# ConvFFN up projection on TensorE: 64-column and 32-column products side by side in a round, against rounds of one width

## The chip, the cores and the metric

The kernel runs on all 8 cores of one Trainium2 chip, one program, no traffic between cores. Each core computes 64 of the 512 tokens. The metric is the device time in microseconds of the slowest core; lower is better. Engines are named as in the profile: PE is TensorE (PEld its weight loads), DVE VectorE, ACT ScalarE, POOL GpSimd, SP the queue that issues the weight transfers.

## The reference

One decoder layer: a token mixing part (sparse attention, a state space branch, gated linear attention, merged and projected) and then a ConvFFN. The change lies in the ConvFFN alone:

```python
def causal_dwconv(x, w, b):
    T = x.shape[1]
    xp = jnp.pad(x, ((0, 0), (CONV_W - 1, 0), (0, 0)))
    return sum(w[j] * xp[:, j:j + T] for j in range(CONV_W)) + b

def conv_ffn(h, w_up, conv_w, conv_b, w_down):
    u = causal_dwconv(h @ w_up, conv_w, conv_b)
    g, val = jnp.split(u, 2, axis=-1)
    return (jax.nn.gelu(g, approximate=True) * val) @ w_down
```

`h` is 512 x 1024, `w_up` 1024 x 5632, `w_down` 2816 x 1024, everything float32. The convolution reaches two tokens back (CONV_W is 3), so a core needs `h @ w_up` for its own 64 tokens and for the two tokens before them. Those are the "halo".

## The kernel before

Everything up to the FFN input leaves `h2` in SBUF: 8 slices of 128 channels (`k` runs over them in two halves of 4), each with 128 tokens, of which the last 64 are the core's own.

**The up projection** (`up_half`) makes the tokens the stationary operand and streams the weights. Weights come in panels of 1 MB (128 partitions x 4 channel slices x 512 columns), from a ring of 13 places that SP fills in a fixed order; a place is free once `up_used` has counted the half that read it. The 5632 columns are taken in 6 units: five of 2 x 512 columns (`s` is 0 or 1) and one of 2 x 256. A unit has two halves (channel slices 0 to 3, then 4 to 7). In a half, for each slice `k` and each `s`, two products are made with the same moving operand `w[s][:, k]`:

- *own*: stationary 64 tokens, so 64 columns of the array, output in partitions 64 s to 64 s + 63 of `own_bank(u)`. It takes columns 64 s to 64 s + 63 of the array.
- *halo*: stationary 32 tokens (the 32 before the own ones; the last two are needed), output in 32 partitions of `halo_bank(u)`, beginning at `at`. It takes the 32 columns of the array that begin at `at`.

The contraction is over all 128 rows in both. The loop goes over pairs of slices, `kk` being 0 or 2: four own products (two slices, two `s`), then four halo products. Products of the even and the odd slice of a pair land in different 32-partition groups of the halo bank and are summed later by `halo_sum`. A float32 product stands in the trace as two records of load and matmul, one behind the other in the same columns; products in different columns run at the same time. We call a *slot* the time of one such record, a *group* what stands under one value of `kk`, and a *run* what stands in a row with one width (64, 32 or 128 columns).

**Around it.** ACT copies both banks of a finished unit to SBUF (`up_copy`, signal `up_copied`). After each half from unit 1 on, PE turns two blocks of the previous unit (`turn_step`: two transposes through `ident` and two products with `halo_sum`, 128 columns wide). DVE then convolves (`conv`), ACT takes the GELU, DVE multiplies (`gated_product`, into `ff`). After the last unit PE makes the down projection from `ff` (own tokens alone, 64 columns wide, two column halves side by side) and a short tail writes the output. The order on every engine is the order in which the code is written; nothing reorders it by a planner.

For unit 0 PE waits slice by slice for `h2`: DVE writes slices 0 to 3 (L1418, signal `h2_first`), ACT slices 4 to 7 (L940, signal `h2_part`).

`mm` (L1469) is the helper that issues nearly every matmul; most rows of the trace bear its line. In names of the trace, `ring`, `highs`, `r`, `r_kv`, `h_hi` and `h_lo` on the input side are the regions that hold the panels of a half (and `r` the region of `h2` too).

Of the kernel before, what the change touches and what calls it, by code (L numbers as in the profile page):

```python
# [10 lines left out]
ALU = mybir.AluOpType  # L11
# [5 lines left out]
P = 128  # L17
# [3 lines left out]
OWN = T // CORES  # L21
# [31 lines left out]
def count_up(parts):  # L53

    at, n = {}, 0
    for name, uses in parts:
        at[name] = n
        n += uses
    return at
# [62 lines left out]
def high_slot(p):  # L122
# [4 lines left out]
               for i, p in enumerate(SPLIT)}  # L127
# [7 lines left out]
FOLDS, GROUPS, GW = 8, 4, 32  # L135
# [3 lines left out]
ACC = count_up([("x", NK), ("u", NB), ("iqT", 2), ("k", NB),  # L139
                ("v", NT), ("q", 1), ("qT", 1), ("gk", 2), ("gq", 1), ("gqT", 1),  # L140
                ("gv", NT), ("gr", 1), ("gl0", 1), ("kt", 2), ("gl1", 1), ("gatt", 2), ("gl2", 1), ("kv", 4),
# [24 lines left out]
def s_use(h):  # L166

    return SIDE["att"] + max(2 * h - 1, 0)
# [20 lines left out]
def build_program(nc):  # L189
# [19 lines left out]
    with ctx:  # L209
        def sb(name, shape, dt=F32):  # L210
            return ctx.enter_context(nc.sbuf_tensor(name, shape, dt))

        def sem(name):
            return ctx.enter_context(nc.semaphore(name))
# [4 lines left out]
        def tiles(region, n):  # L219
            return region.rearrange("p (a t) -> p a t", a=n)  # L220
# [23 lines left out]
        ident = sb("ident", [P, P])  # L244
# [3 lines left out]
        halo_sum = sb("halo_sum", [P, 2, 2])  # L248
# [79 lines left out]
        x1, h2n, h2 = r2[:, 2048:3072], r2[:, 3072:4096], tiles(r2[:, 0:1024], NK)  # L328
# [8 lines left out]
        front_used, up_used, down_used = sem("front_used"), sem("up_used"), sem("down_used")  # L337
# [9 lines left out]
        consts, cpair_ready, w2_moved, w2_ready = sem("consts"), sem("cpair_ready"), sem("w2_moved"), sem("w2_ready")  # L347
# [21 lines left out]
        m_top, h2_first, h2_part = sem("m_top"), sem("h2_first"), sem("h2_part")  # L369
# [22 lines left out]
        def own_bank(u):  # L392
            return bank[(ACC["out"] + 2 * (u % 2)) % 4]

        def halo_bank(u):
            return bank[(ACC["out"] + 2 * (u % 2) + 1) % 4]
# [14 lines left out]
        def acc_copied(eng, n):  # L411
            eng.wait_ge(acc_out[n % 4], n // 4 + 1)
# [37 lines left out]
        def panel(p, width):  # L450
            return panel_at(p).rearrange("p (k n) -> p k n", n=width)

        def panel_parts(p, width):

            return [v.rearrange("p (k n) -> p k n", n=width) for v in (high_at(p), low_at(p))]

        def panel_here(eng, p):
            eng.wait_ge(panel_in[slot(p)], 16 * (LOADED[p] + 1))
# [52 lines left out]
        def _(pool):  # L511
# [14 lines left out]
            pool.memset(chunkmask[0:GC, GC:P], 0.0).then_inc(consts, 1)  # L526
            pool.wait_ge(consts, 6)
            pool.tensor_copy(wide[:, :], wide_f).then_inc(consts, 1)
            ends = ident.ap().rearrange("p (s q c) -> p s q c", s=2, q=2)[:, :, :, 30:32]
            pool.tensor_tensor(halo_sum[:, :, :], ends[:, :, 0], ends[:, :, 1], ALU.add).then_inc(consts, 1)  # L530


            pool.wait_ge(c_here, 16)
# [437 lines left out]
        def _(dve):  # L971
# [469 lines left out]
            def gated_product(t):  # L1441
                dve.wait_ge(gelu_out, t + 1)
                k = [k for _, _, k in step_blocks(t)]
                tt_(ff[:, k[0]:k[1] + 1:k[1] - k[0]], gel[:, t % 2], cb[:, t % 2, 2:4], ALU.mult).then_inc(ff_ready, 1)
# [22 lines left out]
        def _(pe):  # L1467
            def mm(dst, w, moving, start, stop, signal=None, **kw):
                ins = pe.matmul(dst, w, moving, start=start, stop=stop, **kw)  # L1469
                if signal is not None:  # L1470
                    ins.then_inc(signal, 1)
# [222 lines left out]
            for b in range(GP // GROUPS):  # L1694
                for cc in range(2):
                    for at in range(GROUPS):
# [3 lines left out]
                           skip_group_check=True)  # L1700
# [62 lines left out]
            for half in range(2):  # L1763
                panel_split(pe, PAN["gkq"] + half)
                w = panel_parts(PAN["gkq"] + half, BW)
                for a in range(3):
# [3 lines left out]
                    for k in range(4):  # L1770
                        for i, (wp, hp) in enumerate(PARTS):
                            start, end = half == k == i == 0, half == 1 and k == 3 and i == 2
                            signal = acc_done if end else front_used if half == 0 and a == 2 and k == 3 and i == 2 else None
# [96 lines left out]
            for i in range(HA + 2):  # L1870
                if i < HA:
                    n, half = s_use(i), slice(DH * (i % 2), DH * (i % 2) + DH)
# [60 lines left out]
            def up_half(u, half):  # L1933


                if u < 2 and half == 0:
                    for i in range(2):
                        acc_copied(pe, ACC["out"] + 2 * u + i)
                elif half == 0:
                    pe.wait_ge(up_copied, 2 * u - 2)  # L1940
                whole = u < UNITS - 1
                width = BW if whole else BW // 2
                for j in range(2 * u, 2 * u + 1 + whole):
                    panel_here(pe, UP + 2 * j + half)
                w = [panel(UP + 4 * u + 2 * s + half, BW) if whole else
                     panel(UP + 4 * u + half, BW)[:, :, width * s:width * s + width] for s in range(2)]
                for kk in range(0, 4, 2):
                    for k in (kk, kk + 1):
                        if u == 0:
                            if 4 * half + k in (3, 7):  # L1950
                                acc_copied(pe, ACC["h2T"] + half)
                            else:
                                pe.wait_ge((h2_first, h2_part)[half], k + 1)
                        for s in range(2):
                            mm(own_bank(u)[OWN * s:OWN * s + OWN, 0:width], h2[:, 4 * half + k, P - OWN:P], w[s][:, k],
                               half == k == 0, half == 1 and k == 3, skip_group_check=True)
                    for s in range(2):
                        for k in (kk, kk + 1):
                            at = GW * (2 * s + k - kk)
                            mm(halo_bank(u)[at:at + GW, 0:width], h2[:, 4 * half + k, P - OWN - GW:P - OWN], w[s][:, k],  # L1960
                               half == kk == 0, half == 1 and kk == 2, up_used if s and k == 3 else None,
                               skip_group_check=True)

            def turn_step(t):

# [13 lines left out]
            for u in range(UNITS):  # L1979
                for half in range(2):  # L1980
                    up_half(u, half)
                    if u:
                        turn_step(2 * u - 2 + half)

            slow_copied(pe, SLOW["gates"] + 2)
            for j in range(NF // 2):
                panel_here(pe, DOWN + j)
                pe.wait_ge(ff_ready, min(2 * (j // 2) + 2, 11))
                for kk in range(2):
                    for c in range(2):  # L1990
                        mm(slow[OWN * c:OWN * c + OWN, :], ff[:, 2 * j + kk], panel(DOWN + j, D)[:, kk, BW * c:BW * c + BW],
                           j == kk == 0, j == NF // 2 - 1 and kk == 1, down_used if kk and c else None,
                           skip_group_check=True)
# [82 lines left out]
```

## Time and profile before

| | |
|---|---|
| median of 3 runs | 487.65 us (486.57 to 494.52) |
| profiled execution, own time | 490.28 us |
| its span, slowest core (core 6) | 488.5 us |
| spans of the other cores | 477.1 to 486.2 us |
| mean granted TensorE clock, core 6 | 0.918 of full |
| PE busy, share of the span | 86% |
| DVE, ACT, POOL busy | 49%, 35%, 23% |
| up projection on core 6 | from 387.9 to 462.3 us |
| down projection and tail | from there to 488.5 us |

All rows below are of core 6, the slowest. Times are microseconds from the start of the span. A granted clock of 1.00 is 2.4 GHz, 0.50 is 1.2 GHz; 0.81 occurs as well. "Busy" of PE is the time covered by at least one matmul, whether it fills the array or a part of it.

### The profile page before, as it was taken

How to read it: one execution, taken by the hardware profiler on the slowest of the kernel's cores; microseconds unless marked ns; L12 is line 12 of the kernel's file. 1: busy time of each engine (PE TensorE's matmuls, PEld its weight loads, DVE VectorE, ACT ScalarE, POOL GpSimd, SP SyncE). 2: the span in 40 equal slices, each digit the busy share in tenths (PEclk: the TensorE clock that was granted, in tenths of full speed). 3: DMA queues.
4: the chain of work that ended last, by engine and by line, in shares of the span. 5: the costliest groups of instructions: out<-in, count | busy, mean ns of one | idle time of the engine just before them, and what ended most of it. 6: DMA issues, size and time to landing. Idle time of an engine off the chain costs nothing.

```text
span 488.5 us, 5773 instructions; the slowest of 8 cores (477.1 to 488.5 us)
## 1 busy us (share of the span) xinstructions
PE 421.1 (86%) x2204; PEld 237.4 (49%) x2204; DVE 237.0 (49%) x570; ACT 173.0 (35%) x257; POOL 110.5 (23%) x116
## 2 busy tenths in 40 slices
PE   0649999958989976999987999999869599999995
PEld 0415667835666725776532454547547222333431
DVE  2799833994499958010131131135793402444631
ACT  6640444402440122352336236566715311111210
POOL 3690089550100007330220000003654000000000
PEclk9957998996989997979998899999988798999999
DMA  8996543693342685332399999555487999999800
GB/s 246 331 344 233 172 174 99 247 210 135 146 113 87 174 248 181 112 123 111 138 297 333 346 343 322 199 178 209 172 284 266 320 346 361 342 329 323 292 0 21
DMA packets 16715, 108.80 MB, mean 223 GB/s; under 512 B 2128, under 2 KB 2272, under 8 KB 4400
## 3 DMA queue, kind: packets, MB, share of 16 engines
q1 hardware_dynamic: 14560, 103.03, 62.7%
q0 software_dynamic: 1536, 4.48, 3.3%
q10 hardware_dynamic: 592, 0.94, 0.7%
q8 instruction: 17, 0.28, 0.2%
q14 instruction: 10, 0.08, 0.1%
HBM read 106.60 MB, written 1.57 MB: 221 GB/s over the span
## 4 chain that ended last, share of the span: by engine, by line
PE 65%; DVE 15%; DMA 11%; issue 4%; ACT 3%; SPq 1%; ACTq 0%; DVEq 0%
PE bank L1469 61%; DMA h_lo<-panels 5%; DMA ring<-panels 4%; PE bank L1584 2%; DVE ring_r L486 2%; DMA r<-x 1%; DVE r_tmp L978 1%; DVE h_lo_r L1104 1%; PE bank L1974 1%; DVE r_tmp L976 1%; DVE r_tmp L977 1%; DVE r_tmp L979 1%; ACT highs_r L630 1%; DVE r_kv L1102 1%; SPq L503 1%
## 5 line engine op out<-in xcount | busy, mean ns | idle before, releaser
L1469 PE MATMUL bank<-h_hi_r,highs_r 128*128 128x512 f32 x80 | 36.0, 450 | 13.5 <-DVE ring_r L486 8.0
L486 POOL TENSOR_TENSOR ring_r<-ring,highs_r 128x2048 fp32r<-128x2048 f32 x5 | 22.7, 4556 | 95.0 <-ACT highs_r L630 95.0
L1469 PE MATMUL bank<-ring,r_s 128*128 128x512 f32 x80 | 36.4, 604 | 4.3 <-DMA ring<-panels 3.8
L1469 PE MATMUL bank<-ring,r 128*64 128x512 f32 (+3 forms) x136 | 39.8, 573 | 0.0
L1430 DVE TENSOR_SCALAR r_s<-bank,cols_sb 128x64 f32<-128x64 f32 x44 | 12.1, 337 | 46.1 <-PE bank L1469 46.0
L1469 PE MATMUL bank<-h_hi_r,ring_r 128*128 128x512 f32 x80 | 34.4, 430 | 0.0
L1469 PE MATMUL bank<-h_lo_r,highs_r 128*128 128x512 f32 x80 | 34.4, 430 | 0.0
L630 ACT ACTIVATE highs_r<-ring 128x2048 fp32r<-128x2048 f32 x13 | 24.8, 1908 | 20.4 <-DMA ring<-panels 11.8
L1469 PE MATMUL bank<-highs_r,h_hi_r 128*128 128x512 f32 (+1 forms) x72 | 29.8, 413 | 0.0
L1469 PE MATMUL bank<-highs,r 128*64 128x512 f32 (+1 forms) x80 | 28.9, 636 | 0.0
L1469 PE MATMUL bank<-highs_r,h_lo_r 128*128 128x512 f32 (+1 forms) x72 | 28.2, 392 | 0.0
L1469 PE MATMUL bank<-ring_r,h_hi_r 128*128 128x512 f32 (+1 forms) x72 | 28.2, 392 | 0.0
L1469 PEld LDWEIGHTS bank<-h_hi_r,highs_r 128*128 128x128 f32 x80 | 17.0, 212 | 21.9 <-issue 9.4
L1469 PEld LDWEIGHTS bank<-ring,r_s 128*128 128x128 f32 x80 | 14.7, 190 | 25.1 <-issue 18.0
L1469 PE MATMUL bank<-ring,cpad 128*32 128x512 f32 x160 | 22.2, 639 | 4.7 <-DMA ring<-panels 4.5
L630 ACT ACTIVATE r<-bank 128x512 f32<-128x512 f32 (+1 forms) x26 | 14.6, 589 | 32.7 <-PE bank L1469 30.2
L1584 PE MATMUL bank<-ident,r 128*128 128x128 f32 x44 | 8.3, 367 | 20.4 <-DVE r L1030 14.9
L1324 DVE CUSTOM_DVE_ANT_0 r_tmp<-bank,mb 128x512 f32<-128x512 f32 x8 | 5.5, 690 | 39.8 <-PE bank L1469 39.8
L630 ACT ACTIVATE gemv<-bank 128x512 f32<-128x512 f32 x12 | 7.2, 597 | 49.1 <-PE bank L1469 40.3
L1469 PE MATMUL bank<-h_hi,r 128*64 128x512 f32 (+1 forms) x80 | 22.6, 645 | 0.0
L1469 PE MATMUL bank<-h_lo,r 128*64 128x512 f32 (+1 forms) x80 | 21.5, 622 | 0.0
L1469 PE MATMUL bank<-r 64*64 64x128 f32 (+5 forms) x136 | 20.8, 401 | 0.0
(395 smaller groups left out, 873.0 us busy)
## 6 DMA issues: line engine op xcount, KB each, us to landing
ring<-panels SPq DMA_DIRECT2D x58, 1024.0 KB, 9.0
h_hi<-panels SPq DMA_DIRECT2D x12, 1024.0 KB, 10.0
h_lo<-panels SPq DMA_DIRECT2D x12, 1024.0 KB, 9.8
r<-panels SPq DMA_DIRECT2D x6, 1024.0 KB, 12.2
highs<-panels SPq DMA_DIRECT2D x6, 1024.0 KB, 9.1
r<-x SPq DMA_DIRECT2D x4, 512.0 KB, 8.0
r_kv<-panels SPq DMA_DIRECT2D x2, 1024.0 KB, 13.6
u_dram<-r_u POOLq DMA_DIRECT2D x1, 1024.0 KB, 4.9
```

Of the source, the lines that this page charges most:

```text
L486: eng.tensor_tensor(low_at(p), panel_at(p), high_at(p).bitcast(F32), ALU.subtract).then_inc(signal, 1)
L503: sp.dma_start(panel_at(p), panels[p]).then_inc(panel_in[slot(p)], 16)
L630: act.activation(dst, src, ACT.Copy, scale=scale).then_inc(signal, 1)
L976: st.do(tt_(t[0], ar, br, ALU.mult))
L977: st.do(tt_(t[1], ai, bi, ALU.mult))
L978: st.do(tt_(t[2], ar, bi, ALU.mult))
L979: st.do(tt_(t[3], ai, br, ALU.mult))
L1102: ts(hT[:, k], hT[:, k], pre[:, k:k + 1], mod[:, k:k + 1], ALU.mult, ALU.add).then_inc(h_whole, 1)
L1324: dve.tensor_tensor_reduce(logit[:, i % 2], side(n)[:, :], mb, -(DH ** -0.5), 3.0e38, ALU.add, ALU.min, amax[:, i:i + 1]).then_inc(side_ou ...
L1430: ts(cb[:, t % 2, r], turned(t)[:, b, s, 2:2 + OWN], col("conv_w", 2 * 2 * NF + ch), col("conv_b", ch), ALU.mult, ALU.add).then_inc(conv_0, 1)
L1469: ins = pe.matmul(dst, w, moving, start=start, stop=stop, **kw)
L1584: ins = pe.transpose(acc(n)[0:size, P * i:P * i + P], src[:, size * i:size * i + size], ident[:, :])
```

## The change

Inside a group the order of the sixteen-record sequence is new. Before: own(kk, s 0), own(kk, s 1), own(kk+1, s 0), own(kk+1, s 1), then the four halo products. After: own(kk, 0), halo(kk) for both `s`, own(kk, 1), halo(kk+1) for both `s`, own(kk+1, 0), own(kk+1, 1). The halo products of the even slice now take columns 64 to 127 (beside own(kk, 0) in columns 0 to 63), those of the odd slice columns 0 to 63 (beside own(kk, 1) in 64 to 127). `halo_sum` is built for the new arrangement of the halo bank (slice parity outside, `s` inside). The signal `up_used` moves to the last own product of a half. In unit 0 both slices of a pair are awaited ahead of the first product of the pair.

```diff
-            ends = ident.ap().rearrange("p (s q c) -> p s q c", s=2, q=2)[:, :, :, 30:32]
-            pool.tensor_tensor(halo_sum[:, :, :], ends[:, :, 0], ends[:, :, 1], ALU.add).then_inc(consts, 1)
+            ends = ident.ap().rearrange("p (q s c) -> p q s c", q=2, s=2)[:, :, :, 30:32]
+            pool.tensor_tensor(halo_sum[:, :, :], ends[:, 0], ends[:, 1], ALU.add).then_inc(consts, 1)
...
-                for kk in range(0, 4, 2):
-                    for k in (kk, kk + 1):
-                        if u == 0:
-                            if 4 * half + k in (3, 7):
-                                acc_copied(pe, ACC["h2T"] + half)
-                            else:
-                                pe.wait_ge((h2_first, h2_part)[half], k + 1)
-                        for s in range(2):
-                            mm(own_bank(u)[OWN * s:OWN * s + OWN, 0:width], h2[:, 4 * half + k, P - OWN:P], w[s][:, k],
-                               half == k == 0, half == 1 and k == 3, skip_group_check=True)
+
+                def own(k, s, signal=None):
+                    mm(own_bank(u)[OWN * s:OWN * s + OWN, 0:width], h2[:, 4 * half + k, P - OWN:P], w[s][:, k],
+                       half == k == 0, half == 1 and k == 3, signal, skip_group_check=True)
+
+                def halo(k):
                     for s in range(2):
-                        for k in (kk, kk + 1):
-                            at = GW * (2 * s + k - kk)
-                            mm(halo_bank(u)[at:at + GW, 0:width], h2[:, 4 * half + k, P - OWN - GW:P - OWN], w[s][:, k],
-                               half == kk == 0, half == 1 and kk == 2, up_used if s and k == 3 else None,
-                               skip_group_check=True)
+                        at = GW * (2 * (1 - k % 2) + s)
+                        mm(halo_bank(u)[at:at + GW, 0:width], h2[:, 4 * half + k, P - OWN - GW:P - OWN], w[s][:, k],
+                           half == 0 and k < 2, half == 1 and k >= 2, skip_group_check=True)
+
+                for kk in (0, 2):
+                    for k in (kk, kk + 1) if u == 0 else ():
+                        if k == 3:
+                            acc_copied(pe, ACC["h2T"] + half)
+                        else:
+                            pe.wait_ge((h2_first, h2_part)[half], k + 1)
+                    own(kk, 0)
+                    halo(kk)
+                    own(kk, 1)
+                    halo(kk + 1)
+                    own(kk + 1, 0)
+                    own(kk + 1, 1, up_used if kk else None)
```

PE's order in one group of unit 1 (its first half, first group; `highs` is the panel of s 0, `ring` that of s 1, `r2` holds `h2`, bank0 is the own bank and bank1 the halo bank). Before:

```order
L1469 MATMUL bank0<-highs,r2 64x512
L1469 MATMUL bank0<-ring,r2 64x512
L1469 MATMUL bank0<-highs,r2 64x512
L1469 MATMUL bank0<-ring,r2 64x512
L1469 MATMUL bank1<-highs,r2 32x512 x2
L1469 MATMUL bank1<-ring,r2 32x512 x2
```

The same group after:

```order
L1469 MATMUL bank0<-highs,r2 64x512
L1469 MATMUL bank1<-highs,r2 32x512
L1469 MATMUL bank1<-ring,r2 32x512
L1469 MATMUL bank0<-ring,r2 64x512
L1469 MATMUL bank1<-highs,r2 32x512
L1469 MATMUL bank1<-ring,r2 32x512
L1469 MATMUL bank0<-highs,r2 64x512
L1469 MATMUL bank0<-ring,r2 64x512
```

The eight products are the same; the width changes twice in a group before (64 to 32 and back to 64 or 128), four times after.

PE's order at the start of unit 0, with its waits. Before:

```order
L1469 MATMUL bank2<-h_hi,r2 64x512 [waits panel_in5,panel_in4,h2_first,acc_out3,acc_out2]
L1469 MATMUL bank2<-h_hi,r2 64x512
L1469 MATMUL bank2<-h_hi,r2 64x512 [waits h2_first]
L1469 MATMUL bank2<-h_hi,r2 64x512
L1469 MATMUL bank3<-h_hi,r2 32x512 x4
```

After:

```order
L1469 MATMUL bank2<-h_hi,r2 64x512 [waits panel_in5,h2_first,panel_in4,acc_out3,acc_out2]
L1469 MATMUL bank3<-h_hi,r2 32x512 x2
L1469 MATMUL bank2<-h_hi,r2 64x512
L1469 MATMUL bank3<-h_hi,r2 32x512 x2
L1469 MATMUL bank2<-h_hi,r2 64x512 x2
```

The wait for the second slice stands ahead of the first product now. On DVE, ACT and SP the order is the same.

## Rows read from the trace of the kernel before

**Rows 1.** Chain that ended last, in order: start, us, engine and line.

```profile
387.94 20.47 PE bank L1469 x96
...
454.57 3.29 PE bank L1469 x34
...
464.77 17.44 PE bank L1469 x82
```

**Rows 2.** Windows of core 6: columns as in the first line.

```profile
core 6: us, PE busy (x) PEld busy (x) DVE busy (x) ACT busy (x) POOL busy (x), PEclk, DMA share, GB/s
387.87:401.44 13.57, 13.57 (x65) 2.91 (x65) 0.96 (x5) 1.50 (x4) 0.00 (x0) 0.84 1.01 347
401.44:408.34 6.90, 6.90 (x36) 1.41 (x32) 0.00 (x0) 2.46 (x3) 0.00 (x0) 0.81 0.99 348
416.20:422.60 6.40, 6.40 (x41) 1.94 (x39) 2.93 (x13) 1.02 (x3) 0.00 (x0) 1.00 0.97 358
462.30:482.20 19.90, 19.90 (x95) 6.80 (x94) 6.08 (x27) 2.31 (x5) 0.00 (x0) 1.00 0.01 3
```

**Rows 3.** Timeline of PE, one group: start us, us, what.

```profile
416.26 0.64 PE L1469 MATMUL bank<-r 128*64 128x512 f32 x1
416.26 0.64 PE L1469 MATMUL bank<-ring,r 128*64 128x512 f32 x1
416.74 0.59 PE L1469 MATMUL bank<-r 128*64 128x512 f32 x1
...
417.17 0.59 PE L1469 MATMUL bank<-r 128*64 128x512 f32 x1
...
417.60 0.59 PE L1469 MATMUL bank<-ring,r 128*64 128x512 f32 x1
418.13 0.62 PE L1469 MATMUL bank<-r 128*32 128x512 f32 x2
...
418.58 0.60 PE L1469 MATMUL bank<-r 128*32 128x512 f32 x2
418.59 0.60 PE L1469 MATMUL bank<-ring,r 128*32 128x512 f32 x2
419.12 0.64 PE L1469 MATMUL bank<-r 128*64 128x512 f32 x1
...
421.46 0.60 PE L1469 MATMUL bank<-ring,r 128*32 128x512 f32 x2
```

**Rows 4.** Timeline of the weight loads, same half.

```profile
416.31 0.14 PEld L1469 LDWEIGHTS bank<-r 128*64 128x64 f32 x1
...
418.12 0.11 PEld L1469 LDWEIGHTS bank<-r 128*32 128x32 f32 x2 [0.81 <-issue]
...
419.12 0.13 PEld L1469 LDWEIGHTS bank<-r 128*64 128x64 f32 x1 [0.84 <-issue]
...
421.98 0.14 PEld L1974 LDWEIGHTS bank<-ident,r 128*128 128x128 f32 x1 [0.84 <-issue]
...
422.65 0.13 PEld L1469 LDWEIGHTS bank<-r 128*64 128x64 f32 x1
```

**Rows 5.** Timelines of unit 5, 256 columns: weight loads, then the turn behind the half.

```profile
454.62 0.63 PEld L1469 LDWEIGHTS bank<-ring,r 128*64 128x64 f32 x8
455.63 0.16 PEld L1469 LDWEIGHTS bank<-ring,r 128*32 128x32 f32 x8 [0.39 <-issue]
456.20 0.41 PEld L1469 LDWEIGHTS bank<-ring,r 128*64 128x64 f32 x6 [0.41 <-issue]
...
457.79 0.33 PE L1974 MATMUL bank<-ident,r 128*128 128x128 f32 x1
```

**Rows 6.** Waits from 388 to 482 us, all engines: total, times, longest.

```profile
DVE r_s L1430 <- PE bank L1469: 46.0, 10, 20.4
```

**Rows 7.** Timeline of DVE where `h2` is written.

```profile
387.19 1.36 DVE L1418 TENSOR_SCALAR r<-bank,fpre,fmod 128x128 f32<-128x128 f32 x4 [0.88 <-PE bank L1584]
```

**Rows 8.** Matmuls of 16 rows, and windows there and behind (columns as in rows 2).

```profile
204.51 2.38 PE L1469 MATMUL bank<-grow,wgate_sb 16*128 16x512 f32 x4
...
203.40:206.80 3.40, 3.40 (x14) 1.73 (x12) 0.13 (x1) 1.37 (x3) 0.89 (x1) 0.82 0.10 24
206.80:210.20 3.40, 3.40 (x10) 2.80 (x10) 1.37 (x2) 3.23 (x4) 0.00 (x0) 0.50 0.84 289
```

## The prediction

> **What bounds the kernel now.** I read the chain of waits first. It ends in PE, and from the first product of the up projection to the last of the down projection it is PE alone: 20.47 us for the first three halves and a bit, pieces such as the 3.29 us of a half of unit 5, then 17.44 us of down projection [rows 1]. So whatever the change does to PE's time in these 74 us goes to the end at full price, in either direction. The windows say the same: PE is busy in every microsecond of the stage [rows 2]. The DMA engines are near their limit beside it (share 0.97 to 1.01), but PE waits for no panel, and DVE waits 46.0 us in total for PE in the stage [rows 6]. No other engine is anywhere near.
>
> Busy is not full, though. The timeline of one group shows what the array really does [rows 3]. Own products of `s` 0 and `s` 1 start together (both at 416.26): they lie in different columns. The next slot starts at 416.74, then 417.17 and 417.60, so a slot of 512 columns takes 0.43 us once a run is going and 0.48 at its head. Then the width changes: from the last own start at 417.60 to the first halo start at 418.13 it is 0.53 us, 0.10 more than a slot. The two halo slots (four products side by side) start at 418.13 and 418.58, and the next own one at 419.12, again 0.53 to 0.54 later. Every change of width costs some 0.15 us, head and tail together.
>
> **What a change of width is.** Everything turns on this. The weight loads tell it [rows 4]. Inside a run they come ahead: the second slot's load stands at 416.31, while the first streams. Across a change none does: the load queue sits 0.81 us idle, and the 32-column load comes at 418.12, some 0.09 us after the last own product has finished streaming (417.60 + 0.43). The array is emptied first.
>
> Is it the whole array that has to be empty, or only the columns that the next product wants? Before, all columns always end together, so the trace has no case in which the two answers lie far apart, but it has a small one. The four halo products start one behind the other by some 0.01 us; the row at 418.58 is those in columns 0 to 63, that at 418.59 those in columns 64 to 127 [rows 3]. The next own product wants columns 0 to 63 only. Its load comes at 419.12 [rows 4]: 0.54 after the start in its own columns, but 0.52 to 0.53 after the last start anywhere. In the other changes the distance from the last start anywhere is the same: 417.60 to 418.12 is 0.52, and 421.46 to 421.98, where the next product is 128 wide and must wait for all, is 0.52. The distance is constant when counted from the last product issued, whichever columns it had. That is at the edge of what the rows resolve, but it points one way: a change of width waits for all of the array.
>
> The Trainium skill has this as a rule: TensorEngine Tiling (Array Packing), section Tiling Modes, says that changing the tiling mode, not just the tile, drains TensorE, and lists 128x64 and 128x32 as different configurations. It speaks against this change; by it a product of 64 columns and one of 32 are never in the array together. By this rule the sum is the one below; read as a rule for products that share columns only, the sum would be near zero. The rows above agree with the first reading.
>
> **What the change makes of a half, if the whole array has to empty.** No product is added or taken away. In a group the widths are 64, 32, 64, 32, 64 instead of 64, 32. own(kk, 0) runs alone in half the array for two slots, then two halo products in the other half for two slots, then own(kk, 1) alone, then two halo products, then the last two own products side by side; behind these own(kk+2, 0) follows in the same width but finds its columns taken, and has two slots alone. The prices of the runs, from [rows 3]:
>
> - 64 wide, four slots: 416.26 to 418.13, 1.87 us.
> - 32 wide, two slots: 418.13 to 419.12, 0.99 us.
> - 64 wide, two slots: not in the trace; 1.87 less two slots of 0.43 is 1.01 us. Its bounds are 0.86 (two bare slots) and 1.07 (0.53 + 0.54). I take 1.01.
>
> A half before is 2 x (1.87 + 0.99) = 5.72 us, which is what stands there (416.26 to 421.98 [rows 3, 4]). A half after is four runs of 64 with two slots (4 x 1.01), one with four (1.87), and four runs of 32 (4 x 0.99): 4.04 + 1.87 + 3.96 = 9.87 us. That is **4.15 us more per half**: eight more slots (3.4 us) and five more changes (0.7 us). Ten halves at 512 columns: 41.5 us.
>
> Unit 5 has 256 columns [rows 5]. The four-slot run takes 1.01 us (454.62 to 455.63), the 32-wide run 0.57 (to 456.20), the half 3.17 (to 457.79). A slot is half of 0.43, 0.215, so a two-slot run is 0.58. After: 4 x 0.58 + 1.01 + 4 x 0.57 = 5.61, 2.44 more; two halves, 4.9 us.
>
> Small terms. In unit 0 no turn stands between the halves, nor ahead of unit 1: the last pair of a half and the next own(0, 0) become one run, 1.87 instead of 1.01 + 1.01, 0.15 less, twice: -0.3. The first product now waits for the second slice of `h2`, one of four that DVE writes in 1.36 us [rows 7]: +0.3. `halo_sum` is written once at the start, the same size: nothing. `up_used` moves from a halo to an own product, still the last of the half: nothing. The turns (0.67 us, 421.98 to 422.65 [rows 4]) are the same, since they were fenced by changes of width before too.
>
> **Sum:** 41.5 + 4.9 - 0.3 + 0.3 = **46.4 us**, all on the path. The profiled execution took 490.28, so it would be 536.7; against the median of 487.65 it is **534.0**. What could hide it? Nothing in the stage waits for anything but PE. The panels come as fast as they are freed, now with time to spare, and as PE never waited for one, that gives nothing back. The down projection's 19.9 us [rows 2] stand behind it unchanged.
>
> **The clock** is the unknown in it. In the first three halves core 6 was granted 0.84 and 0.81 [rows 2]: 13.57 us for two halves that cost 11.44 at full clock, 6.90 for one of 5.72, about 3.3 us lost. With the array half empty the 0.81 may not be granted down at all, which gives 3.3 us back (531). If instead 0.81 lay over all of the added time, 46.4 / 0.81 adds 10.9 us (545). The low bound of the two-slot run (0.15 us on 4 runs in a half) is 6 us below, but a change of width without its price is hard to believe beside rows that all show it. I take the middle, no change in what the clock takes.
>
> **Rivals.**
>
> *Only the wanted columns must be empty* (the one that ends "not slower"). Then the two halves of the array work through their own queues: columns 0 to 63 have own, own, halo, halo, own, own slots, as before, with two changes of width in a group, as before. Price: the 0.3 us of the first wait, so **488**. It decides if a 32-wide load starts while a 64-wide product still streams in the other half. For it: tiles of one width do run independently side by side [rows 3]. Against it: the distances above.
>
> *Mixed widths cost nothing at all.* Twelve slots in a row per half, 12 x 0.43 + 0.15 = 5.31, 0.41 less; at 256 columns 12 x 0.215 + 0.14 = 2.72, 0.45 less. Together -5.0, with the wait -4.7: **483**. The panels might take back half of it, as the DMA share is 0.97 at 6.40 us per half [rows 2]: 483 to 485. Against it: both things that it needs are absent from the trace.
>
> *The array empties, and the clock falls to 1.2 GHz as well.* There is a stretch in which PE was busy without a gap, from 204.51 on with matmuls of 16 rows, and behind it the granted clock was 0.50 from 206.8 to 210.2 [rows 8]. A half-filled up projection could meet the same. At half clock in all of the stage each slot doubles: 200 slots of 0.43 and 40 of 0.215 are 94.6 us more, 629 in all; a fifth of the stage would give **553**. Against it: half of the columns with all rows is far more than 16 rows.
>
> **How the numbers follow.** The array empties, clock much as now: 0.82, at **534.0**. It empties and the clock falls for a good part: 0.06. Only the wanted columns wait: 0.06. Mixed widths are free: 0.05. Something unforeseen that is faster still: 0.01. For 8 in 10 the first case is nearly enough: 527 (clock given back, runs somewhat cheaper) to 546 (the added time at 0.81, and the spread of runs). A measurement of this kernel tells 2% from no change; below 477.9 is 0.01, within 2% (478 to 497) 0.11, slower than that 0.88.
>
> **What the changed profile would show.** In a group, 64-wide and 32-wide rows that never overlap, with 0.52 us from each last start to the next load of the other width; lone own products in runs of two slots, 1.01 us; a half of 9.87 us and a period with its turn of 10.5 instead of 6.39; the stage at about 120 us instead of 74.4; a DMA share well below 1 in it; the chain still PE. A 32-wide row that starts within 0.05 us of a 64-wide one would prove the step on the empty array wrong, and with it the forecast. A granted clock of 0.50 in the stage would leave that step right and the size wrong.

## The result and the profile after

The changed kernel takes **531.95 us** (median of 4 runs, 530.92 to 532.86) against 487.11 us (median of 4, 486.28 to 494.52). One of the four runs of before, the 494.52, is a slow one, 1.7% above the fastest; slow runs are left out of this ratio and of all times and ratios below. The ratio is **1.093**, 95% interval 1.0903 to 1.0955; against the median of the other three runs of before, 486.57, the change costs 45.4 us. The forecast was 534.0, with 527 to 546 as its range. The profiled execution took 531.64 us, its slowest core, again core 6, 529.9.

The chain that ended last, core 6 (start, us, engine and line). The stage from the first own product to the down projection is PE alone, as before [rows 1]:

```profile
386.55 30.78 PE bank L1469 x96
417.88 9.93 PE bank L1469 x34
428.35 9.93 PE bank L1469 x34
438.82 9.93 PE bank L1469 x34
...
491.19 5.66 PE bank L1469 x34
...
506.14 17.44 PE bank L1469 x82
```

A half with its turn now repeats every 10.47 us (428.35 to 438.82), against 6.39 [rows 3, 4]; one of unit 5 every 6.21 against 3.83. The down projection has its 17.44 us as before. Windows of core 6, the first the whole stage, the second one period, the third the down projection (columns as in [rows 2]):

```profile
386.55:503.60 117.05, 117.05 (x444) 28.55 (x444) 26.77 (x120) 11.92 (x26) 0.00 (x0) 0.99 0.56 215
...
428.40:438.87 10.47, 10.47 (x39) 2.46 (x38) 2.92 (x13) 0.94 (x3) 0.00 (x0) 1.00 0.53 202
...
503.60:523.60 20.00, 19.98 (x97) 6.83 (x95) 6.08 (x27) 2.36 (x5) 0.00 (x0) 1.00 0.00 0
```

The stage takes 117.1 us instead of 74.4. PE is "busy" in all of it, before and after: the busy time does not tell that half of the array stands empty in eight of the ten slots of a group (the lone own products and the lone halo pairs), where before it never did. The DMA share, which nobody waits for, went from about 0.97 to 0.53.

What a group looks like is best seen in the weight loads (timeline of the loads, core 6, first group of a half and the head of the next; to be held against [rows 4]):

```profile
428.40 0.19 PEld L1469 LDWEIGHTS bank<-r 128*64 128x64 f32 x2
429.40 0.11 PEld L1469 LDWEIGHTS bank<-r 128*32 128x32 f32 x1 [0.81 <-issue]
429.41 0.11 PEld L1469 LDWEIGHTS bank<-ring,r 128*32 128x32 f32 x1
...
430.39 0.19 PEld L1469 LDWEIGHTS bank<-ring,r 128*64 128x64 f32 x2 [0.84 <-issue]
431.39 0.11 PEld L1469 LDWEIGHTS bank<-r 128*32 128x32 f32 x1 [0.81 <-issue]
...
432.37 0.13 PEld L1469 LDWEIGHTS bank<-r 128*64 128x64 f32 x1 [0.84 <-issue]
432.38 0.13 PEld L1469 LDWEIGHTS bank<-ring,r 128*64 128x64 f32 x1
```

The product own(kk, 0) begins at 428.40 in columns 0 to 63, alone. The halo products of the same slice want columns 64 to 127, in which nothing has run since the turn, and their loads come at 429.40 nevertheless, 1.00 us later, behind both records of the own product. Then own(kk, 1) at 430.39, the other two halo products at 431.39, and the pair of own products at 432.37. The rows of the matmuls themselves say the same: the halo products start at 429.41, and from their last start, 431.85, to the next own one, 432.37, it is 0.52 us.

```profile
429.41 0.62 PE L1469 MATMUL bank<-ring,r 128*32 128x512 f32 x1
...
431.84 0.59 PE L1469 MATMUL bank<-r 128*32 128x512 f32 x1
431.85 0.59 PE L1469 MATMUL bank<-ring,r 128*32 128x512 f32 x1
432.37 0.64 PE L1469 MATMUL bank<-r 128*64 128x512 f32 x1
```

In this group no product of one width starts within 0.5 us of the last start of the other. (The ends of matmul rows are modelled: by them rows of both widths overlap by some 0.06 us, before as after, such as 417.60 + 0.59 against 418.13 in [rows 3]. So starts and loads are compared here, not ends.) Nor is it a matter of where the new product sits: all four idle stretches of the load queue are 0.81 to 0.84 us long, as before a change of width in the old kernel [rows 4].

### The profile page after: what moved, and what is told of

Same layout as the page of the kernel before. It is cut to its first block, busy times and chain, and to the rows that moved or that the text cites. A ratio compares the mean times of both kernels' runs of the same rounds, so it can differ in the third digit from the quotient of the medians.

```text
span 529.9 us, 5777 instructions; the slowest of 8 cores (521.9 to 529.9 us)
## 1 busy us (share of the span) xinstructions
PE 459.2 (87%) x2204; PEld 238.0 (45%) x2204; DVE 235.9 (45%) x570; ACT 171.7 (32%) x257; POOL 110.7 (21%) x116
## 4 chain that ended last, share of the span: by engine, by line
PE 66%; DVE 15%; DMA 10%; ACT 4%; issue 3%; POOL 1%; SPq 1%; ACTq 0%; DVEq 0%
PE bank L1469 62%; DMA h_lo<-panels 5%; DMA ring<-panels 4%; DVE ring_r L486 2%; PE bank L1584 2%; DMA cols_sb<-cols 1%; ACT highs_r L630 1%; DVE h_lo_r L1104 1%; PE bank L1981 1%; POOL ring_r L486 1%; DVE r_tmp L976 1%; DVE r_tmp L978 1%; SPq L503 1%; DVE r_tmp L979 1%; DVE r_kv L1102 1%
## 5 line engine op out<-in xcount | busy, mean ns | idle before, releaser
L1469 PE MATMUL bank<-ring,r 128*64 128x512 f32 (+3 forms) x136 | 51.6, 558 | 0.0
L1469 PE MATMUL bank<-ring,r_s 128*128 128x512 f32 x80 | 39.5, 647 | 5.3 <-DMA ring<-panels 4.8
L1469 PE MATMUL bank<-highs,r 128*64 128x512 f32 (+1 forms) x80 | 35.9, 605 | 0.0
L1469 PE MATMUL bank<-h_lo_r,highs_r 128*128 128x512 f32 x80 | 33.2, 415 | 0.0
L630 ACT ACTIVATE highs_r<-ring 128x2048 fp32r<-128x2048 f32 x13 | 24.8, 1906 | 22.6 <-DMA ring<-panels 14.2
L1469 PE MATMUL bank<-h_hi,r 128*64 128x512 f32 (+1 forms) x80 | 31.1, 637 | 0.1
L1469 PE MATMUL bank<-h_lo,r 128*64 128x512 f32 (+1 forms) x80 | 29.5, 605 | 0.0
L1469 PEld LDWEIGHTS bank<-ring,r_s 128*128 128x128 f32 x80 | 15.8, 205 | 28.1 <-issue 20.3
L1469 PE MATMUL bank<-r 64*64 64x128 f32 (+5 forms) x136 | 27.6, 403 | 0.0
L955 ACT ACTIVATE r_s<-r_s 128x128 f32<-128x128 f32 x11 | 3.4, 310 | 60.9 <-DVE r_s L1435 60.9
```

Source lines behind the costliest of these rows:

```text
L630: act.activation(dst, src, ACT.Copy, scale=scale).then_inc(signal, 1)
```

## Experiments

Two sets of four kernels, each set on one chip with runs of the kernel before beside it (486.5 us, median of 17, and 487.2, median of 8). `ready(k)` in the excerpts holds the unit-0 waits for slice `k`.

### One width, changed order: own products as two of 32 columns

```diff
                 def own(k, s, signal=None):
-                    mm(own_bank(u)[OWN * s:OWN * s + OWN, 0:width], h2[:, 4 * half + k, P - OWN:P], w[s][:, k],
-                       half == k == 0, half == 1 and k == 3, signal, skip_group_check=True)
+                    for i in range(2):
+                        at = OWN * s + GW * i
+                        mm(own_bank(u)[at:at + GW, 0:width], h2[:, 4 * half + k, P - OWN + GW * i:P - OWN + GW * i + GW],
+                           w[s][:, k], half == k == 0, half == 1 and k == 3, signal if i else None, skip_group_check=True)
```

> The order of the changed kernel, but each own product of 64 columns is made as two of 32 columns beside each other (twice as many own instructions, the same slots), so that own and halo products have one width. Theory A (any change of column width empties the whole array): with one width there is nothing to empty, the six slots of a group follow each other at 0.43 us, a half takes 12 x 0.43 + 0.15 = 5.31 us instead of 9.81, and the kernel comes to 483 us, or 484 to 486 if the panels, which arrive at the pace of 6.4 us for two, begin to bind. Theory B (what costs is the order itself: own and halo products by turns, in two banks and two halves of the array, are not started side by side): nothing changes against the changed kernel, 532 us.

Measured: 481.4 us (median of 4), ratio **0.988** (0.9853 to 0.9911). Chain of its slowest core, two halves:

```profile
405.08 5.41 PE bank L1469 x50
411.04 5.41 PE bank L1469 x50
```

A period of 5.96 us, of which the turn is 0.66: 5.29 to 5.30 for the half, where theory A said 5.31. The timeline of one group shows own and halo products together in a slot (at 405.14 and 405.16 the "x3" is the two own products of 32 columns and one halo product, all on the panel of `s` 0, and the "x1" is the halo product on the other panel):

```profile
405.14 0.63 PE L1469 MATMUL bank<-highs,r 128*32 128x512 f32 x3
405.16 0.62 PE L1469 MATMUL bank<-ring,r 128*32 128x512 f32 x1
405.59 0.60 PE L1469 MATMUL bank<-highs,r 128*32 128x512 f32 x3
...
406.02 0.60 PE L1469 MATMUL bank<-ring,r 128*32 128x512 f32 x3
...
406.88 0.60 PE L1469 MATMUL bank<-highs,r 128*32 128x512 f32 x2
```

From the changed kernel to this one only the width of the own products (and with it their number) differs, and 50 us go. Theory B is refuted: rounds shared by own and halo products work, in the very order and places of the change, once the width is one. The panels did not bind either, though the DMA share was 1.00 (window of 40 us in the stage, columns as before):

```profile
400.00:440.00 40.00, 40.00 (x368) 13.85 (x360) 17.27 (x77) 7.30 (x15) 0.00 (x0) 1.00 1.00 339
```

Run again in the second set:

> The kernel with own products of two times 32 columns in the changed order once more, to stand beside the next three on one chip: 12 slots and one change of width in a half, 5.29 us, ratio about 0.988 to before (481 us).

It gave 481.55 us, 0.9881 (0.986 to 0.9902).

### One width, the order of before

```diff
-                    own(kk, 0)
-                    halo(kk)
-                    own(kk, 1)
-                    halo(kk + 1)
-                    own(kk + 1, 0)
-                    own(kk + 1, 1, up_used if kk else None)
+                    for k in (kk, kk + 1):
+                        ready(k)
+                        own(k, 0)
+                        own(k, 1)
+                    halo(kk)
+                    halo(kk + 1, up_used if kk else None)
```

> Own products as two of 32 columns, but in the order of before (own products of two slices, then the four halo products). Theory A: with one width the order costs nothing either way, a half takes 5.29 us as in the changed order, 481 us. If own and halo products by turns had a price or a gain of their own beside the change of width, this would differ from the run in the changed order.

Measured: 481.2 us (median of 5), 0.9866 (0.9838 to 0.9894); the interval overlaps that of the run above for the most part. Its halves repeat every 5.95 us, as there:

```profile
404.59 5.41 PE bank L1469 x50
410.54 5.41 PE bank L1469 x50
```

With one width the order has no price and no gain that these runs can tell.

### New places, order of before

Places in the array and `halo_sum` as in the change, own products 64 wide, order as in the excerpt above (`+` lines).

> The new places of the halo products in the array and the halo bank and the new halo_sum, with the order of before (four own products, then four halo products). Theory A: the order of widths is that of before, so no change, 487 us. Theory C (part of the 45 us is due to the new places, a halo product of the even slice in columns 64 to 127): between 487 and 532 us.

Measured: 487.2 us (median of 11), 1.0005 (0.9987 to 1.0023). The places cost nothing, so the 45 us is in the order of the products; the two runs with one width show that the order costs only where it changes the width.

### Pairs of own products, halo products of one slice alone

```diff
+                for k in range(4):
+                    ready(k)
+                    own(k, 0)
+                    own(k, 1)
+                    halo(k, up_used if k == 3 else None)
```

> The places of the changed kernel, but the two own products of a slice stay side by side and only the halo products stand alone in half of the array: own, own, halo, halo for each of the four slices. Eight changes of width in a half (four before, nine after) and 16 slots (12 before, 20 after). Theory A: four runs of 1.01 and four of 0.99 us, 8.00 us a half, 2.28 more than before; at 256 columns 1.43 more; together +25.7 us, 513 us, less up to 3 us for the clock. Theory B (own and halo by turns is what costs): here they alternate even more often than in the changed kernel in slices, 532 us or so.

Measured: 511.29 us, 1.0503 (1.0473 to 1.0533), 24.8 us more. Chain of its slowest core:

```profile
420.44 8.09 PE bank L1469 x34
429.07 8.09 PE bank L1469 x34
```

A period of 8.63, so 7.97 for the half, where 8.00 was expected. Theory B expected some 532 us.

### Two changes of width in a half

```diff
+                for k in range(4):
+                    ready(k)
+                    own(k, 0)
+                    own(k, 1)
+                for k in range(4):
+                    halo(k, up_used if k == 3 else None)
```

> All own products of a half (8), then all its halo products (8): two changes of width in a half instead of four, the slots as before. Theory A: 3.59 us own and 1.85 us halo, 5.44 instead of 5.72 us a half, 3.3 us less in all, 484 us; if the panels bind, 485 to 487 us. Theory B expects the same sign, with no number of its own.

Measured: 483.2 us (median of 5), 0.9919 (0.9893 to 0.9945), 3.3 us less. Period 6.10, so 5.44 for the half, as theory A said; this run does not tell the theories apart:

```profile
412.07 5.56 PE bank L1469 x34
418.18 5.56 PE bank L1469 x34
```

### One width the other way: halo products of 64 columns

```diff
-            ends = ident.ap().rearrange("p (q s c) -> p q s c", q=2, s=2)[:, :, :, 30:32]
-            pool.tensor_tensor(halo_sum[:, :, :], ends[:, 0], ends[:, 1], ALU.add).then_inc(consts, 1)
+            ends = ident.ap().rearrange("p (s c) -> p s c", s=2)[:, :, 62:64]
+            pool.tensor_copy(halo_sum[:, :, :], ends).then_inc(consts, 1)
...
-                        at = GW * (2 * (1 - k % 2) + s)
-                        mm(halo_bank(u)[at:at + GW, 0:width], h2[:, 4 * half + k, P - OWN - GW:P - OWN], w[s][:, k],
-                           half == 0 and k < 2, half == 1 and k >= 2, signal if s else None, skip_group_check=True)
+                        mm(halo_bank(u)[OWN * s:OWN * s + OWN, 0:width], h2[:, 4 * half + k, 0:OWN], w[s][:, k],
+                           half == k == 0, half == 1 and k == 3, signal if s else None, skip_group_check=True)
```

The order is that of the pairs.

> The other way to one width: halo products of 64 columns (all 64 tokens ahead of the own ones), side by side for the two s, summed over all slices in the bank, halo_sum picks the last two tokens. 16 slots and one change of width in a half. Theory A, by prices of 0.43 a slot and 0.15 a change: 7.0 us a half, 1.3 more than before (5.73), at 256 columns 0.4 more, together +13.6 us, 500 us. The kernel with pairs of own and halo products has the same 16 slots and eight changes and stood at 511: the difference of 11 us is seven changes in each of twelve halves (12.3 by the price). If the full array itself were slower than a half-filled one, this would come out nearer to 511.

Measured: 500.1 us, 1.0253 (1.0231 to 1.0275), 12.9 us more. Period 7.68, so 7.02 for the half:

```profile
416.16 7.14 PE bank L1469 x34
423.84 7.14 PE bank L1469 x34
```

The same 16 slots as the pairs and the same order of own and halo products, with twice the work in the halo products, and yet a half takes 0.95 us less (8.63 less 7.68), 11.4 us in twelve halves: seven changes of width in each, 0.136 apiece.

### Both turns of a unit together

```diff
                 for half in range(2):
                     up_half(u, half)
-                    if u:
+                if u:
+                    for half in range(2):
                         turn_step(2 * u - 2 + half)
```

> One width, changed order, and the two turns of a unit one behind the other after its second half instead of one after each half. Five times a change to 128 columns and one back are saved, each 0.15 us: -1.5 us against the run with one width, 479.5 us. Against it: the convolution of a unit's first blocks begins half a unit later; nothing waits for it as long as the down projection finds ff written. If it does not, the gain turns to zero or a loss of a few us, seen as waits of PE for ff in the down projection.

Measured: 481.11 us, 0.9876 (0.9856 to 0.9896), no different from the 0.9881 of the same kernel without this edit. The gain is there and is given back. Chain of the slowest core:

```profile
410.01 10.56 PE bank L1469 x98
420.57 0.26 PE bank L1987
421.68 10.56 PE bank L1469 x98
...
451.17 1.10 DVE r_s L1430 x4
452.27 1.54 DVE r_s L1435 x8
454.32 0.48 ACT r L630
454.84 0.33 PE bank L1987
```

A unit takes 11.67 us (410.01 to 421.68) instead of 2 x 5.96, 0.25 less, five times, where 0.3 was expected. But at the end the last turn waits. It needs ACT's copy of unit 5; that stands on ACT behind the GELU of a step whose convolution DVE began only at 451.17, since its turn came late. The first down products start at 451.63 in this kernel and the last turn at 454.84, 3.2 us later; without the edit it is 453.60 to 455.46, 1.9 us. The timelines of PE, first with the edit, then without:

```profile
451.63 1.94 PE L1469 MATMUL bank<-ring,r 128*64 128x512 f32 x8
454.84 0.33 PE L1987 MATMUL bank<-ident,r 128*128 128x128 f32 x1 [1.26 <-ACT r L630]
...
453.60 1.94 PE L1469 MATMUL bank<-ring,r 128*64 128x512 f32 x8
455.46 0.33 PE L1987 MATMUL bank<-ident,r 128*128 128x128 f32 x1
```

So the 1.2 us gained are paid back there with 1.3. The expectation had looked at `ff` for the down projection and not at the copy that the last turn itself waits for.

### The prices

With n slots of 512 columns and m changes of width in a half (the one to the turn counted):

| kernel | n | m | half, us | 0.43 n + 0.145 m |
|---|---|---|---|---|
| one width, either order | 12 | 1 | 5.29 | 5.31 |
| two changes | 12 | 2 | 5.44 | 5.45 |
| before, new places | 12 | 4 | 5.73 | 5.74 |
| halo 64 wide | 16 | 1 | 7.02 | 7.03 |
| pairs | 16 | 8 | 7.97 | 8.04 |
| changed kernel | 20 | 9 | 9.81 | 9.91 |

Two prices, one for a slot and one for a change, give all six to within 0.1 us, and they stood in the rows of before: 0.43 between starts in a run, 0.15 per change (0.145 in the table, which fits better). Where there are many changes even that is a little high: (7.97 - 16 x 0.43) / 8 is 0.136 and (9.81 - 20 x 0.43) / 9 is 0.134.

## Why the prediction was right

The mechanism and the path held; what was off was the size of three terms and the account of the clock.

*The empty array.* The step on which everything hung was that a change of width waits for all of the array and not for the wanted columns only. In the rows of before it rested on 0.01 to 0.02 us, which is the last digit that they print, so they alone were too thin for a chance of 0.82; the sign was right, but by little. The changed kernel shows it with 1.00 us between the start of the own product and the loads for columns that were free. The Trainium skill (TensorEngine Tiling (Array Packing), Tiling Modes) says that changing the tiling mode drains TensorE, and the trace agrees with it, by these 1.00 us, in the reading by which the whole array drains. Both rivals that needed overlap (488 and 483) fell with this one row.

*The runs.* A two-slot run 64 wide, a length that the trace of before does not have, was put at 1.01 us, between bounds of 0.86 and 1.07, and is 1.00 (428.40 to 429.40). A 32-wide one was put at 0.99, the one of four products; with two products it is 0.98 to 0.99 (429.40 to 430.39, 431.39 to 432.37). The half came to 9.81 us for 9.87 forecast, the half of unit 5 to 5.55 (period 6.21 less 0.66) for 5.61. So the work at full clock grew by 10 x 4.08 + 2 x 2.38 = 45.6 us instead of the 46.4 forecast.

*The small terms.* The wait for the second slice of `h2` was put at 0.3 us and is 0.13: in the chains the transposes that feed it end at 384.45 + 1.97 = 386.42 and the up projection begins at 386.55, where before it began at once (385.97 + 1.97 = 387.94). The run that joins the two halves of unit 0 is there, 396.94 to 398.80, 1.86 us for the 1.87 taken (loads of core 6):

```profile
396.94 0.20 PEld L1469 LDWEIGHTS bank<-h_hi,r 128*64 128x64 f32 x4 [0.84 <-issue]
...
398.80 0.14 PEld L1469 LDWEIGHTS bank<-h_lo,r 128*32 128x32 f32 x4 [0.81 <-issue]
```

*The base.* Of the 2.1 us between 534.0 and 531.95, 1.0 is the added time (46.4 for 45.4) and 1.1 the base: the forecast started from 487.65, the median of three runs, and the three that the ratio uses have theirs at 486.57.

*The path.* Nothing hid it and nothing was given back by transfers: PE waited for no panel before, and the down projection is unchanged.

*The clock.* The value taken, "no change in what the clock takes", fits the medians, and does not hold between the two profiled executions. The prediction put 3.3 us lost in the first three halves down to the 0.81. They were two things: 1.2 GHz at the head of the stage (0.50 to about 391), and 0.81 behind it, from about 398 to 413.5, beyond the three halves that it looked at. Core 6 of before:

```profile
387.94:391.00 3.06, 3.06 (x8) 0.70 (x8) 0.89 (x4) 1.50 (x4) 0.00 (x0) 0.50 0.96 337
391.00:397.30 6.30, 6.30 (x38) 1.44 (x40) 0.00 (x0) 0.00 (x0) 0.00 (x0) 0.99 1.04 364
397.30:413.20 15.90, 15.90 (x82) 3.84 (x76) 2.63 (x12) 2.77 (x4) 0.00 (x0) 0.82 0.99 348
```

And of after:

```profile
386.55:389.10 2.55, 2.55 (x4) 0.45 (x6) 0.76 (x4) 1.47 (x4) 0.00 (x0) 0.50 0.98 336
...
401.40:417.00 15.60, 15.60 (x56) 3.05 (x52) 0.00 (x0) 2.46 (x3) 0.00 (x0) 1.00 0.56 223
```

At 0.50 half of the time is lost: 1.5 us before and 1.3 after, so the head stayed. At 0.81, from 398.4 to 413.6 in windows of half a microsecond, 2.9 us are lost before and nothing after. The stage of core 6 grew by 42.7 us (74.4 to 117.1) where the full-clock terms say 45.6; these 2.9 are the clock. That would fit the thought of the prediction, that a half-empty array spares the 0.81. But the kernel with new places and the order of before, whose array is as full as before, did not have it either (window of its slowest core):

```profile
401.40:413.50 12.10, 12.10 (x76) 3.83 (x76) 3.75 (x17) 2.19 (x4) 0.00 (x0) 1.00 1.00 340
```

Of the ten kept traces only that one of before has the 0.81 in this stage, there on all eight cores; the nine others (the changed kernel and the eight experiments) have it there on none. Between medians the growth is 45.4 us, against the 45.6 of the full-clock terms, so most executions of before seem to have run without it; their traces were not kept. What sets the 0.81 in one execution and not in another stays open.

*The clock rival* (a fall to 1.2 GHz, 553) did not come: the granted clock was 0.50 at the head of the stage, as before the change, and 1.00 on every core from 392 us to its end.

*A fear that did not hold.* The prediction said that if mixed widths were free, panels might take back half of the gain (483 to 485). The kernels with one width have the same slots as that case, and got all of it, 481.2 to 481.6; 0.44 us a half instead of 0.41.

## What to carry to other kernels

When products of different width share TensorE, count two things: slots (the longest queue of any column group) and changes of width, each of which empties the whole array (0.15 us here, and no overlap across it). Products of 64 and of 32 columns were never side by side in any run here; cutting the wide product into pieces of the narrow width lets them be, and gave the fastest kernels of this study: 0.987 to 0.988 of before, with 50% more products in the up projection. Busy time of PE shows neither the empty half nor the change; the gap between the last start of one width and the first load of the other does.

## What the runs showed of the hardware

- At a granted clock of 1.00, from the last start of a 512-column float32 record to the first load of another width it is 0.52 us (417.60 to 418.12 before), and the columns that stood free did not shorten it in the changed kernel; inside a width the next start comes after 0.43.
- Eight more products in a half (24 of 32 columns for 8 of 64 and 8 of 32) cost PE no time: four records side by side start within 0.02 us of each other, and the slot stays 0.43.
- A DMA share of 1.00 did not yet mean that PE waited. With one width PE used two panels of 1 MB in 5.96 us (352 GB/s, worked out from the two), the DMA engines moved 339 GB/s, and PE waited for no panel. The difference must have come from panels that lay ready in the ring of 13 places; an estimate from the two rates is 0.5 MB, half a panel, in the 40 us of the window.
